# Down phases of a streaming encoder: nine adding transfers on the chip become VectorE sums, and the weights' adding transfers are reordered

## The chip, the cores and the metric

The kernel runs on one core of one Trainium2 chip. The metric is device time in microseconds of one execution; lower is better. Before the change three runs gave 2065.92, 2062.72 and 2064.92 us, median 2064.92 us. The engines are called PE (TensorE), DVE (VectorE), ACT (ScalarE), POOL (GpSimd) and SP (SyncE).

## The reference, cut to what matters

Two layers of an encoder over 512 prompt positions and 64 sample positions (576 together, `NT`), all float32. What the change touches is the last product of the four gated feed-forward halves:

```python
def ffn_half(x, g, wg, wu, wd):            # D_MODEL 1024, D_FF 2816
    h = rmsnorm(x, g)
    return x + 0.5 * ((jax.nn.silu(h @ wg) * (h @ wu)) @ wd)

def layer(h, ...):
    h = ffn_half(h, n1, w1g, w1u, w1d)     # phase 0 of layer 0, phase 2 of layer 1
    z = rmsnorm(h, nm) @ w_in              # "mixing": attention and so on
    ...
    h = h + m @ w_out
    h = ffn_half(h, n2, w2g, w2u, w2d)     # phase 1, phase 3
```

## The kernel before, in words

A "down phase" is the product `(...) @ wd` of one `ffn_half`, with its scaling and the addition to `h`. There are four, `ph` 0 to 3. Each value is split into a high part (ACT copies it to the fp32r type) and a low part (DVE subtracts the high part), and each product is three matmuls: high by high, low by high, high by low. The 2816 x 1024 weight matrix and the 2816 x 576 hidden matrix `hid` are each cut in 2 x 2 blocks, and instead of eight block products the phase makes seven (a Strassen scheme). The hidden's halves of 288 positions are named EARLY and LATE; its rows are 2 x 11 tiles of 128 (`KH` = 11). The seven products are the stages M2, M1, M7, M6, M5, M3, M4, in this order on PE. A stage has three groups n (4, 4 and 3 row tiles; n = 0 to 20), and a group has two units u (u = 0 to 41) of 256 output columns. A unit of a four-row group is 24 matmuls, a stage 132; M4 does both units' columns in another order, units 36 to 38 first and then 39 to 41.

Some stages need a sum of weight blocks. These are made by adding transfers: POOL issues a DMA with `accum_op=ALU.add` that adds rows from the weight in device memory onto a block already on the chip. The block `wz` (`down_block`) carries M1, M7, M6 and M3 one after another: SP loads it once for M1, and each later stage is one adding transfer per group, issued when the earlier stage's low parts of that group are made (`lows_made`). M5's weights are groups 12 to 14 in `wd` (`down_weights`): SP loads them, then POOL adds to them.

POOL's order in a phase (function `down` of POOL, L1001 to L1052): the three adds for M7 (L1008 through `add_to_block`), the three adds for groups 12 to 14, M6's first group, one transfer between tiles (`acc11 += acc_u`, L1012 through `add_part`), M6's other groups, a wait for "c11:scale" and `h += acc11`, M3's three groups, three transfers `hid LATE += hid far LATE` (M4's operand, "T4"), and then `acc21 += acc_u`, `h += acc21`, `acc22 += acc_u`, `h += acc22`, each behind a wait for DVE. The transfers between tiles on the chip are nine in a phase.

The order on every engine is written out by hand and each engine works it off in order. ACT (`down`, from L1236) makes the high part of each unit (L1224, `unit_high`, when the weight has landed and the ring slot is free: four slots, so PE must have used the unit four before) and of each group's operand (L1215, `part_high`), and copies products from PSUM (L1234, `keep_product`). DVE (`down`, L2394 on) makes the low parts (L2125 `unit_low`, L2119 `part_low`), the sums T3, T2 and T1 of the hidden (L2099 to L2107, `part_sum`), the output sums (L2132 `pair_sum`, L2138 `scale_sums`), and in M4 `pair_out` (L2146 to L2152) and `tile_out_of` (L2163, L2166). At the end of phases 0 and 2, DVE and ACT also make what mixing needs (L2078, L2084, L1091, L1096), ACT makes the first two weights of mixing (`high`, L1078) and POOL their low parts (L965); PE starts mixing with product `z:k` and then a sum of squares (L1610).

Of the kernel before, what the change touches and what calls it, by code (L numbers as in the profile page):

```python
# [92 lines left out]
T3_SUM, T2_SUM, T1_SUM = 0, 3, 6  # L93
COPIED_AT = (5, 6, 11, 12, 17, 17, 18, 18)
N_XSUMS = 9
M_STEPS = ["c11:scale", "u2:0", "u2:1", "c21:scale", "u4:0", "u4:1", "c22:scale",
# [305 lines left out]
def build(nc, a, outs):  # L402
    ctx = ExitStack()
    with ctx:
# [218 lines left out]
        t4_added = [sem(f"down_t4_added{g}") for g in range(GROUPS)]  # L623
        c11_added, c21_added, c22_added = sem("c11_added"), sem("c21_added"), sem("c22_added")
# [82 lines left out]
        def _(sp):  # L707
# [67 lines left out]
            def down(layer, w, weights):  # L775
# [26 lines left out]
                lows_made(sp, ph, 4)  # L802
                group(12, KH, second)
                lows_made(sp, ph, 6)
# [8 lines left out]
                for signal in t4_added:  # L813
                    sp.wait_ge(signal, 16 * (ph + 1))
# [134 lines left out]
        def _(pool):  # L949
# [51 lines left out]
            def down(layer, w, weights):  # L1001
# [8 lines left out]
                def add_part(dst, src, signal):  # L1010
                    stand_alone(pool)
                    nc.gpsimd.dma_start(dst[:, :, :], src[:, :, :], accum_op=ALU.add).then_inc(signal, 16)  # L1012

                def add_to_block(stage, k0, cols, groups=range(GROUPS)):

                    before = IN_Z[IN_Z.index(stage) - 1]
                    for g in groups:
# [21 lines left out]
                for g in range(GROUPS):  # L1039
                    rows = slice(4 * g, 4 * g + GROUP_K[g])  # L1040
                    pool.wait_ge(x_sum, N_XSUMS * ph + T2_SUM + g + 1)
                    pool.wait_ge(x_low, N_GROUPS * ph + g + 1)
                    add_part(hid[:, rows, LATE], hid[:, KH + rows.start:KH + rows.stop, LATE], t4_added[g])
                sums_made(pool, ph, "u2:1")
                pool.wait_ge(m_copied, len(COPIED_AT) * (ph + 1))
                add_part(acc21, acc_u, c21_added)
                sums_made(pool, ph, "c21:scale")
                add_part(h[:, 4:KD, LATE], acc21, c21_added)
                sums_made(pool, ph, "u4:1")
                add_part(acc22, acc_u, c22_added)  # L1050
                sums_made(pool, ph, "c22:scale")
                add_part(h[:, 4:KD, EARLY], acc22, c22_added)  # L1052
# [11 lines left out]
        def _(act):  # L1064
# [136 lines left out]
            def part_high(ph, n):  # L1201
# [4 lines left out]
                elif stage != M4:  # L1206
                    act.wait_ge(x_sum, N_XSUMS * ph + {M7: T3_SUM, M6: T2_SUM, M5: T1_SUM}[stage] + g + 1)
                if stage == M4:
                    act.wait_ge(t4_added[g], 16 * (ph + 1))
# [16 lines left out]
            def keep_product(ph, n):  # L1226

                dst, pp = ((acc11, 0), (acc11, 1), (acc_u, 0), (acc_u, 1), (acc22, 0), (acc21, 0), (acc22, 1), (acc21, 1))[n]
# [1637 lines left out]
```

## Time and profile before

| | |
|---|---|
| median of three runs | 2064.92 us |
| profiled execution, its own time | 2065.86 us |
| its span | 2064.1 us |
| PE busy | 1991.1 us, 96% |
| DVE busy | 1653.6 us, 80% |
| ACT busy | 1042.5 us, 51% |
| POOL busy | 460.9 us, 22% |
| DMA queue of POOL (q0) | 66.79 MB, 18.2% of 16 engines |
| DMA queue of SP (q1) | 171.68 MB, 26.7% of 16 engines |
| phases' matmuls from, to | 272 to 408, 894 to 1030, 1282 to 1419, 1905 to 2054 us |

All times of rows are microseconds from the span's start. A row of the timeline gives start, duration, engine, line, operation, tiles, count, and in brackets the engine's idle time before it with what ended it. "PEclk" is the granted clock of TensorE as a share of 2.4 GHz: 0.50 is 1.2 GHz. POOL rows that issue a DMA give the issuing; the landing is seen at the instruction that waits for it.

### The profile page before, as it was taken

The page shows a single profiled execution, that of the slowest core. Times are in us where ns is not written, and L with a number is a line of the kernel's source. Part 1 is how long each engine was busy: PE and PEld are TensorE (multiplying, and loading weights), DVE is VectorE, ACT ScalarE, POOL GpSimd, SP SyncE. Part 2 cuts the span into 40 slices and gives each one's busy share as a digit, 9 for nine tenths or more (in the row PEclk, how much of TensorE's full clock was granted, in tenths as well). Part 3 has the DMA queues.
Part 4 walks back from the last instruction along what each step waited for, and adds up shares of the span by engine and source line. Part 5 has one row for each costly group of instructions (what it writes and reads, how often), then busy time and mean ns, then how long its engine had stood idle before and what let it go on. Part 6 is the DMA issues. An engine that isn't in the chain of part 4 may idle for free. (4 is left out here: it accounts for less than half of the span.)

```text
span 2064.1 us, 39923 instructions
## 1 busy us (share of the span) xinstructions
PE 1991.1 (96%) x14990; PEld 1933.3 (94%) x14990; DVE 1653.6 (80%) x2307; ACT 1042.5 (51%) x1787; POOL 460.9 (22%) x302
## 2 busy tenths in 40 slices
PE   9999998899999999998999999898999999999987
PEld 7999998899889999998999999898987899999987
DVE  7999985856667999985799999667567599999666
ACT  6544454564646544454564444455545464444453
POOL 1222212142112222212112221222411122221220
PEclk9999999999999999999999999999999999999998
DMA  4323389552112323279623233993321123233992
GB/s 133 103 82 101 102 231 202 117 125 66 34 54 82 99 85 102 92 232 203 146 83 102 82 101 127 255 215 81 89 58 44 62 74 99 93 101 98 269 197 73
DMA packets 223473, 242.12 MB, mean 117 GB/s; under 512 B 36096, under 2 KB 175104, under 8 KB 223360
## 3 DMA queue, kind: packets, MB, share of 16 engines
q1 hardware_dynamic: 184064, 171.68, 26.7%
q0 software_dynamic: 37184, 66.79, 18.2%
q10 hardware_dynamic: 2112, 2.10, 0.3%
q8 instruction: 77, 1.26, 0.2%
q14 instruction: 36, 0.29, 0.0%
HBM read 216.28 MB, written 3.62 MB: 107 GB/s over the span
## 5 line engine op out<-in xcount | busy, mean ns | idle before, releaser
L1644 PE MATMUL pair<-t_parts,chunk_high 128*128 128x288 f32 x4480 | 893.9, 296 | 2.3 <-issue 1.7
L1644 PEld LDWEIGHTS pair<-t_parts,chunk_high 128*128 128x128 f32 x4480 | 719.9, 189 | 4.0 <-DVE chunk_low L2209 3.7
L1644 PE MATMUL pair<-t_parts,chunk_low 128*128 128x288 f32 x2240 | 661.9, 295 | 0.0
L1780 PE MATMUL pair<-down_operand,w_high 128*128 128x288 f32 x2112 | 429.5, 299 | 37.5 <-DVE down_operand L2119 37.5
L1644 PEld LDWEIGHTS pair<-t_parts,chunk_low 128*128 128x128 f32 x2240 | 421.7, 188 | 0.0
L1130 ACT ACTIVATE chunk_high<-chunk_sum 128x512 fp32r<-128x512 f32 x320 | 199.5, 631 | 380.3 <-DVE chunk_sum L2197 184.7
L971 POOL TENSOR_TENSOR chunk_low<-set_raw,chunk_high 128x512 fp32r<-128x512 f32 x160 | 228.7, 1439 | 716.1 <-ACT chunk_high L1130 716.1
L1780 PEld LDWEIGHTS pair<-down_operand,w_high 128*128 128x128 f32 x2112 | 344.7, 191 | 39.4 <-DVE down_operand L2119 39.4
L1780 PE MATMUL pair<-down_operand,w_low 128*128 128x288 f32 x1056 | 314.7, 298 | 0.0
L2209 DVE TENSOR_TENSOR chunk_low<-chunk_sum,chunk_high 128x512 fp32r<-128x512 f32 x320 | 207.1, 689 | 7.8
L1780 PEld LDWEIGHTS pair<-down_operand,w_low 128*128 128x128 f32 x1056 | 202.2, 191 | 0.0
L965 POOL TENSOR_TENSOR w_low<-raw,w_high 128x1024 fp32r<-128x1024 f32 (+1 forms) x46 | 114.6, 2495 | 346.3 <-ACT w_high L1078 346.3
L2125 DVE TENSOR_TENSOR w_low<-down_block,w_high 128x1024 fp32r<-128x1024 f32 (+1 forms) x96 | 107.0, 1132 | 91.2 <-ACT w_high L1224 91.2
L1224 ACT ACTIVATE w_high<-down_block 128x1024 fp32r<-128x1024 f32 (+1 forms) x96 | 93.9, 982 | 109.3 <-DMA down_block<-in_w_down_dram 70.1
L1130 ACT ACTIVATE chunk_high<-set_raw 128x512 fp32r<-128x512 f32 x240 | 145.8, 620 | 0.0
L1215 ACT ACTIVATE down_operand<-hidden 128x1152 fp32r<-128x1152 f32 (+1 forms) x72 | 78.0, 1083 | 85.4 <-PE pair L1780 74.7
L2119 DVE TENSOR_TENSOR down_operand<-hidden,down_operand 128x1152 fp32r<-128x1152 f32 (+1 forms) x72 | 90.3, 1254 | 34.1 <-ACT down_operand L1215 34.1
L1593 PE MATMUL pair<-x_high,w_high 128*128 128x288 f32 x448 | 100.0, 306 | 7.3 <-POOL w_low L965 7.3
L1149 ACT ACTIVATE outputs<-outputs 128x576 f32<-128x576 f32 x88 | 59.3, 687 | 87.4 <-DVE outputs L2278 87.3
L1593 PE MATMUL pair<-x_high,w_low 128*128 128x288 f32 x448 | 97.5, 300 | 0.0
L1593 PE MATMUL pair<-x_low,w_high 128*128 128x288 f32 x448 | 97.4, 300 | 0.0
L1008 POOL DMA_DIRECT2D down_block<-in_w_down_dram x36 | 48.5, 1348 | 211.2 <-DVE w_low L2125 167.5
(297 smaller groups left out, 3398.7 us busy)
## 6 DMA issues: line engine op xcount, KB each, us to landing
set_raw<-in_w_gate_dram SPq DMA_DIRECT2D x44, 1024.0 KB, 5.3
set_raw<-in_w_up_dram SPq DMA_DIRECT2D x43, 1024.0 KB, 5.3
down_block<-in_w_down_dram POOLq DMA_DIRECT2D x24, 1024.0 KB, 11.2
down_weights<-in_w_down_dram SPq DMA_DIRECT2D x20, 1024.0 KB, 11.4
raw<-in_w_in_dram SPq DMA_DIRECT2D x20, 512.0 KB, 3.9
down_weights<-in_w_down_dram SPq DMA_DIRECT2D x12, 768.0 KB, 4.8
down_block<-in_w_down_dram POOLq DMA_DIRECT2D x12, 768.0 KB, 10.3
down_block<-in_w_down_dram SPq DMA_DIRECT2D x8, 1024.0 KB, 8.1
```

Source lines behind the costliest of these rows:

```text
L965: nc.gpsimd.tensor_tensor(**low_of(s, slot_size(s))).then_inc(low_ready, 1)
L971: nc.gpsimd.tensor_tensor(out=cl[:, j], in0=set_raw[b][:, :, int(j == A12), 0:P], in1=ch[:, j].bitcast(F32), op=ALU.subtract).then_inc(low ...
L1130: nc.scalar.activation(ch[:, j], src, ACT.Copy).then_inc(chunk_high, 1)
L1149: nc.scalar.activation(g, g, ACT.Silu).then_inc(silu_done, 1)
L1215: nc.scalar.activation(parts_of(n)[0], hid[:, tiles, cols], ACT.Copy).then_inc(x_high, 1)
L1224: nc.scalar.activation(ring_part(wh, u), src, ACT.Copy).then_inc(w_high, 1)
L1593: mm = nc.tensor.matmul(ps[p][:, half, 0:HALF], w, x[:, half * HALF:(half + 1) * HALF], start=first and k == 0 and q == 0, stop=last and k ...
L1644: mm = nc.tensor.matmul(out, c[:, j, p, :], tr[p // 2][:, seat(p), x, t, :], start=p == 0 and n == 0, stop=p == KP - 1 and n == 2)
L1780: mm = nc.tensor.matmul(out, wt, x[:, k, :], start=g == 0 and k == 0 and i == 0, stop=g == GROUPS - 1 and k == GROUP_K[g] - 1 and i == 2)
L2119: nc.vector.tensor_tensor(low, hid[:, tiles, cols], high.bitcast(F32), ALU.subtract).then_inc(x_low, 1)
L2125: nc.vector.tensor_tensor(ring_part(wl, u), src, ring_part(wh, u).bitcast(F32), ALU.subtract).then_inc(w_low, 1)
L2209: nc.vector.tensor_tensor(cl[:, j], src, ch[:, j].bitcast(F32), ALU.subtract).then_inc(low_by_dve, 1)
```

## The change

The nine transfers between tiles go. In their place DVE makes sums: T4 (three parts, `hid LATE += hid far LATE`), and for each of c11, c21 and c22 a ":sum" and an ":add". acc21 no longer starts as a copy of a product by ACT but is written as acc_u + acc22, so two of ACT's eight copies a phase go. POOL's list of a phase is then M7, M6, groups 12 to 14, M3. SP issues the loads of groups 12 to 14 only after all three adds for M7 have landed. DVE makes c11:sum before unit 18, c11:add before unit 20, the T4 parts before unit 21, group 12 and group 15, c21:sum before unit 28, c21:add before unit 30, c22:sum before unit 34, c22:add after unit 38, and unit 38 now comes before the first `pair_out`. At the end of phases 0 and 2, ACT makes mixing's first weight at m = 4 instead of 6 and the second at m = 6 instead of 7.

```diff
@@ SP, down
+                lows_made(sp, ph, 6)
+                for signal in wz_added:
+                    sp.wait_ge(signal, 16 * (3 * ph + 1))
                 group(12, KH, second)
-                lows_made(sp, ph, 6)
                 group(13, KH, second)
                 group(14, KH, second)
...
-                for signal in t4_added:
-                    sp.wait_ge(signal, 16 * (ph + 1))
+                sp.wait_ge(x_sum, N_XSUMS * (ph + 1))
                 group(20, 0, second)
@@ POOL, down
                 add_to_block(M7, KH, second)
+                add_to_block(M6, 0, second)
                 for n in (12, 13, 14):
...
-                add_to_block(M6, 0, second, [0])
-                pool.wait_ge(m_copied, len(COPIED_AT) * ph + 4)
-                add_part(acc11, acc_u, c11_added)
-                add_to_block(M6, 0, second, [1, 2])
-                sums_made(pool, ph, "c11:scale")
-                add_part(h[:, 0:4, LATE], acc11, c11_added)
                 add_to_block(M3, 0, first)
-                for g in range(GROUPS):
...
-                    add_part(hid[:, rows, LATE], hid[:, KH + rows.start:KH + rows.stop, LATE], t4_added[g])
...
-                add_part(acc21, acc_u, c21_added)
...
-                add_part(h[:, 4:KD, EARLY], acc22, c22_added)
@@ ACT, down_to_mixing
+                    if m == 4:
+                        high(layer, ZIN)
                     if m == 6:
-                        high(layer, ZIN)
-                    if m == 7:
                         high(layer, ZIN + 1)
@@ DVE, part_sum
+                else:
+                    dve.wait_ge(x_sum, N_XSUMS * ph + T2_SUM + g + 1)
+                    ins = nc.vector.tensor_tensor(hid[:, rows, LATE], hid[:, rows, LATE], b11, ALU.add)
@@ DVE, new
+            def more_sums(ph, name):
+                if name == "c11":
+                    dve.wait_ge(m_copied, len(COPIED_AT) * ph + 4)
+                else:
+                    sums_made(dve, ph, {"c21": "u2:1", "c22": "u4:1"}[name])
+                    dve.wait_ge(m_copied, len(COPIED_AT) * (ph + 1))
+                dst, add = {"c11": (acc11, acc11), "c21": (acc21, acc22), "c22": (acc22, acc22)}[name]
+                nc.vector.tensor_tensor(dst[:, :, :], acc_u[:, :, :], add[:, :, :], ALU.add).then_inc(m_sum, 1)
+            def add_sums(ph, name):
+                part, cols, tiles = {...}[name]
+                sums_made(dve, ph, f"{name}:scale")
+                nc.vector.tensor_tensor(h[:, tiles, cols], part[:, :, :], h[:, tiles, cols], ALU.add).then_inc(m_sum, 1)
@@ DVE, down
-                    elif n == 8:
+                    elif n == 7:
+                        more_sums(ph, "c11")
+                    elif n == 9:
                         scale_sums(ph, "c11")
-                    elif n == 14:
+                        add_sums(ph, "c11")
+                    elif n == 12:
+                        more_sums(ph, "c21")
+                    elif n == 13:
                         scale_sums(ph, "c21")
+                        add_sums(ph, "c21")
+                    elif n == 15:
+                        more_sums(ph, "c22")
...
                 part_low(ph, 20)
+                unit_low(ph, 38)
+                add_sums(ph, "c22")
                 pair_out(ph, 0)
-                unit_low(ph, 38)
                 pair_out(ph, 1)
```

## Rows read from the trace of the kernel before

**Rows 1.** The page, part 1: engine, busy us and share, instructions.
```profile
PE 1991.1 (96%) x14990; PEld 1933.3 (94%) x14990; DVE 1653.6 (80%) x2307; ACT 1042.5 (51%) x1787; POOL 460.9 (22%) x302
```
**Rows 2.** Waits of PE, whole span: who waited for whom, total us, times, longest.
```profile
PE pair L1780 <- DVE down_operand L2119: 37.5, 8, 8.7
PE pair L1593 <- POOL w_low L965: 7.3, 2, 3.7
PE pair L1780 <- DVE w_low L2125: 6.7, 6, 1.5
```
**Rows 3.** Timeline of PE: the longest pause of each down phase.
```profile
333.27 0.85 PE L1780 MATMUL pair<-down_operand,w_high 128*128 128x288 f32 x2 [8.34 <-DVE down_operand L2119]
...
954.96 0.85 PE L1780 MATMUL pair<-down_operand,w_high 128*128 128x288 f32 x2 [8.39 <-DVE down_operand L2119]
...
1343.30 0.85 PE L1780 MATMUL pair<-down_operand,w_high 128*128 128x288 f32 x2 [8.53 <-DVE down_operand L2119]
...
1966.52 0.85 PE L1780 MATMUL pair<-down_operand,w_high 128*128 128x288 f32 x2 [8.73 <-DVE down_operand L2119]
```
**Rows 4.** Timeline of ACT, phase 0, the wait under that pause.
```profile
328.67 1.06 ACT L1224 ACTIVATE w_high<-down_block 128x1024 fp32r<-128x1024 f32 x1 [13.14 <-DMA down_block<-in_w_down_dram]
```
**Rows 5.** Timeline of POOL, phase 0: issues before and after.
```profile
300.49 4.46 POOL L1008 DMA_DIRECT2D down_weights<-in_w_down_dram  x3
307.12 1.31 POOL L1008 DMA_DIRECT2D down_block<-in_w_down_dram  x1 [2.16 <-issue]
...
336.22 1.31 POOL L1012 DMA_DIRECT2D h<-down_c  x1 [17.64 <-DVE down_c L2138]
```
**Rows 6.** Windows: stretch, length, busy (count) by engine, PEclk, DMA share, GB/s.
```profile
290.00:294.00 4.00, 4.00 (x32) 4.00 (x31) 4.00 (x4) 3.94 (x5) 1.45 (x1) 1.00 1.07 376
...
300.00:325.00 25.00, 24.93 (x188) 24.68 (x186) 13.56 (x12) 9.94 (x11) 9.71 (x8) 1.00 1.13 206
```
**Rows 7.** Windows after the pause of each phase, for the granted clock.
```profile
333.00:339.00 6.00, 5.73 (x30) 5.73 (x31) 3.89 (x4) 2.40 (x5) 2.62 (x2) 0.66 1.13 205
955.00:961.00 6.00, 6.00 (x34) 6.00 (x35) 3.57 (x3) 2.60 (x4) 2.62 (x2) 0.72 1.13 204
1343.00:1349.00 6.00, 5.70 (x29) 5.70 (x30) 3.92 (x4) 2.26 (x5) 2.62 (x2) 0.63 1.13 203
1966.00:1973.00 7.00, 6.48 (x30) 6.49 (x31) 4.13 (x4) 2.62 (x6) 2.65 (x2) 0.57 1.07 191
```
**Rows 8.** DMA issues, all four phases: count, KB each, us to landing.
```profile
down_c<-down_u POOLq DMA_DIRECT2D x12, 576.0 KB, 17.4
...
hidden<-hidden POOLq DMA_DIRECT2D x8, 576.0 KB, 15.1
```
**Rows 9.** Groups by line and form: count, busy us, mean ns.
```profile
L2099 DVE TENSOR_TENSOR hidden<-hidden 128x1152 f32<-128x1152 f32 x8 | 10.8, 1352 | 0.0
```
**Rows 10.** Windows of DVE alone, phase 0: M6 to M3, and M4.
```profile
342.00:385.00 43.00, 29.95 (x29) 1.00 1.06 214
385.00:410.00 25.00, 24.51 (x34) 1.00 0.15 25
```
**Rows 11.** Timeline of DVE, phase 0: operand of group 19, unit 40, collision.
```profile
386.70 1.35 DVE L2119 TENSOR_TENSOR hidden_parts<-hidden,hidden_parts 128x1152 fp32r<-128x1152 f32 x1
...
399.69 1.22 DVE L2125 TENSOR_TENSOR w_low<-down_weights,w_high 128x1024 fp32r<-128x1024 f32 x1
...
409.74 2.49 DVE L2166 TENSOR_TENSOR h<-down_c,h 128x288 f32<-128x288 f32 x1
```
**Rows 12.** Timeline of POOL at the end of phase 0.
```profile
409.58 2.33 POOL L965 TENSOR_TENSOR w_low<-raw,w_high 128x1024 fp32r<-128x1024 f32 x1 [22.05 <-ACT w_high L1078]
```
**Rows 13.** Timeline of PE: mixing's sum of squares.
```profile
420.86 1.24 PE L1610 MATMUL pair<-sq_sum,mean_d 128*128 128x288 f32 x4 [0.66 <-DVE sq_sum L2084]
```
**Rows 14.** Windows: around a pause of 1.5 us, and after one of 3.6 us.
```profile
390.00:395.00 5.00, 3.46 (x27) 3.22 (x26) 4.75 (x8) 2.02 (x3) 0.00 (x0) 1.00 0.29 46
412.00:416.00 4.00, 3.94 (x18) 3.97 (x19) 2.26 (x4) 2.98 (x4) 1.36 (x1) 0.57 0.60 133
```

More of the change, by code:

```diff
@@ L92 @@
 W_LOAD_OF = {0: 1, 2: 1, 12: 3, 13: 2, 14: 1, 18: 1, 19: 3, 20: 1}
[L93 to L96, printed above, removed]
+T3_SUM, T2_SUM, T1_SUM, T4_SUM = 0, 3, 6, 9
+COPIED_AT = (5, 6, 11, 12, 17, 18)
+N_XSUMS = 12
+M_STEPS = ["c11:sum", "c11:scale", "c11:add", "u2:0", "u2:1", "c21:sum", "c21:scale", "c21:add", "u4:0", "u4:1", "c22:sum", "c22:scale", "c22:add",
            "c12:0", "c12:scale0", "c12:1", "c12:scale1", "tile:0", "tile:1", "tile:2", "tile:3"]
@@ L1008, in add_to, with add_to_block @@
                     nc.gpsimd.dma_start(dst, src, accum_op=ALU.add).then_inc(signal, 16)
[L1010 to L1014, printed above, removed]
+                def add_to_block(stage, k0, cols):
                     before = IN_Z[IN_Z.index(stage) - 1]
-                    for g in groups:
+                    for g in range(GROUPS):
                         rows = GROUP_K[g]
@@ L1293, in down_to_gate_up @@
                         square_part(m, slice(0, NT), m)
-                    act.wait_ge(c22_added, 32 * (ph + 1))
+                    sums_made(act, ph, "c22:add")
                     for m in range(4, KD):
@@ L2103, in part_sum @@
                     ins = nc.vector.scalar_tensor_tensor(out=b11, in0=b12_, scalar=-1.0, in1=b11, op0=ALU.mult, op1=ALU.subtract)
-                else:
+                elif i < T4_SUM:
                     dve.wait_ge(x_low, N_GROUPS * ph + GROUPS * M7 + g + 1)
@@ L2130, in pair_sum @@
                 used_units(dve, ph, 2 * GROUPS * stage + 5 + pp)
[L2131 removed]
+                sums_made(dve, ph, {"u2": "c11:sum", "u4": "c21:sum"}[name])
                 nc.vector.tensor_tensor(part, halves(pp + 2 * (stage % 2)), part, ALU.add).then_inc(m_sum, 1)
+            def more_sums(ph, name):
+                if name == "c11":
+                    dve.wait_ge(m_copied, len(COPIED_AT) * ph + 4)
+                else:
+                    sums_made(dve, ph, {"c21": "u2:1", "c22": "u4:1"}[name])
+                    dve.wait_ge(m_copied, len(COPIED_AT) * (ph + 1))
+                dst, add = {"c11": (acc11, acc11), "c21": (acc21, acc22), "c22": (acc22, acc22)}[name]
+                nc.vector.tensor_tensor(dst[:, :, :], acc_u[:, :, :], add[:, :, :], ALU.add).then_inc(m_sum, 1)
             def scale_sums(ph, name):
                 part, cols, sign = {"c11": (acc11, LATE, 0.5), "c21": (acc21, LATE, -0.5), "c22": (acc22, EARLY, -0.5)}[name]
[L2137 removed]
+                sums_made(dve, ph, f"{name}:sum")
                 nc.vector.scalar_tensor_tensor(out=part[:, :, :], in0=part[:, :, :], scalar=sign, in1=rms[:, cols].unsqueeze(1).broadcast_to([P, 4, HALF]),
                                                op0=ALU.mult, op1=ALU.mult).then_inc(m_sum, 1)
+            def add_sums(ph, name):
+                part, cols, tiles = {"c11": (acc11, LATE, slice(0, 4)), "c21": (acc21, LATE, slice(4, KD)), "c22": (acc22, EARLY, slice(4, KD))}[name]
+                sums_made(dve, ph, f"{name}:scale")
+                nc.vector.tensor_tensor(h[:, tiles, cols], part[:, :, :], h[:, tiles, cols], ALU.add).then_inc(m_sum, 1)
             def pair_out(ph, pp):
@@ L2144, in pair_out @@
                 used_units(dve, ph, 2 * GROUPS * M3 + 5 + pp)
-                dve.wait_ge(c22_added, 32 * ph + 16)
+                sums_made(dve, ph, "c22:sum")
                 nc.vector.tensor_tensor(part, halves(2 + pp), part, ALU.add).then_inc(m_sum, 1)
@@ L2150, in pair_out @@
                 sums_made(dve, ph, f"c12:scale{pp}")
-                dve.wait_ge(c11_added, 32 * (ph + 1))
+                sums_made(dve, ph, "c11:add")
                 nc.vector.tensor_tensor(h[:, 2 * pp:2 * pp + 2, EARLY], part, h[:, 2 * pp:2 * pp + 2, EARLY], ALU.add).then_inc(h_ready, 2)
@@ L2160, in tile_out_of @@
                     dve.wait_ge(tile_done, 2 * ph + p // 2 + 1)
-                for signal in (c21_added, c22_added):
-                    dve.wait_ge(signal, 32 * (ph + 1))
+                sums_made(dve, ph, "c22:add")
                 nc.vector.scalar_tensor_tensor(out=part, in0=ps[p // 2][:, p % 2, 0:HALF], scalar=0.5, in1=rms[:, LATE],
@@ L2498, in down_to_gate_up @@
                     for m in range(4, KD):
-                        dve.wait_ge(c22_added, 32 * (ph + 1))
+                        sums_made(dve, ph, "c22:add")
                         y_part(m, EARLY)
```

26 lines of the change are left out of this document (5 added, 21 removed).

## The prediction

> **What bounds the kernel now.** I read the page's busy shares first: PE is busy 96% of the span, DVE 80% [rows 1]. So PE sets the end, and a change can only pay by taking away its pauses or its half-speed stretches. The waits of PE come next: 37.5 us for the operand's low part in eight pauses, 7.3 us at mixing's first weight in two, 6.7 us for low parts of weights in six [rows 2]. PE's timeline places them: one pause of 8.3 to 8.7 us in each of the four phases, together 8.34 + 8.39 + 8.53 + 8.73 = 34.0 us, all at M6's first group (in phase 0 it ends at 333.27) [rows 3]; the other four of the eight share 3.5 us.
>
> The engine named there, DVE, is only the last link. ACT, which makes the high part of M6's first weights (unit 18), sat 13.14 us until 328.67 for the DMA of `down_block` [rows 4]. POOL's timeline says why it was late: that adding transfer was issued at 307.12, straight behind three adding transfers for groups 12 to 14 issued from 300.49 [rows 5], which PE wants one stage later. Windows give the speed of that queue: 206 GB/s with the DMA engines at a share above 1 from 300 to 325, against 376 GB/s at 290 to 294, when SP's plain loads run [rows 6]. At 206 GB/s a block of 1024 KB (1.05 MB) takes 5.1 us, one of 768 KB 3.8, a set of three groups 14.0. Counting back from 328.6, three groups and M6's first need 19.1 us: the queue began them at 309.5, when M7's had just landed. The transfers run one behind the other, and M6 waits for M5's.
>
> **Part 1: the order of the adding transfers.** Without groups 12 to 14 ahead of it, M6's first group is issued at the same 307.1 (it waits for low parts whose time PE's progress sets) and lands about 307.1 + 1.3 (its issue) + 5.1 = 313.5 if nothing else runs. Beside it now run SP's loads of groups 12 to 14, moved behind M7's landing: 2.88 MB at 376 GB/s is 7.7 us. If they all go first, from 309.5 on, it lands at 309.5 + 7.7 + 5.1 = 322.3. PE finishes M7 at 333.27 − 8.34 = 324.9; ACT and DVE need 1.1 + 1.2 us before, so the limit is 322.5. So even the bad end fits, by 0.2 us. The following ones, from that bad end, land at 327 and 331 (M6), 336, 341, 345 (groups 12 to 14), 350, 355, 359 (M3). Needed: a stage is 132 matmuls and 188 of them fill 24.93 us [rows 6], so 17.5 us a stage and 6.4 a four-row group: 329 and 335 for M6, 340, 346, 353 for groups 12 to 14, 357 and later for M3. Nothing in the chain is late, and 3 to 13 us are spare. POOL itself is never behind: it no longer waits, as it did 17.64 us before issuing at 336.22 [rows 5], for DVE's scaling. The gain is 34.0 us of pauses.
>
> The pause also lowers PE's clock. After it the granted clock averages 0.66 over 6 us, 0.72 over 6, 0.63 over 6 and 0.57 over 7 [rows 7]. With 0.5 (1.2 GHz) as the low level, that is 4.1, 3.4, 4.4 and 6.0 us at the low level; less the part that lies before PE resumes (0.3, 0, 0.3, 0.5), 16.8 us of work at half speed, which lose half: 8.4 us. I take all of it as regained; bounds 0, if another pause in its place does the same, and 8.4.
>
> **Part 2: nine transfers less.** Six of 576 KB (three `down_c`, three `h`) and three for the hidden (576, 576, 432 KB) [rows 8]: 5040 KB, 25 us of the saturated queue per phase. Nothing of it is on PE's path itself once M6 is on time, except through the small pauses: PE's other four operand waits, 3.5 us, come at group 16, where the `pair_sum` of M5's result stood behind the transfers for c21. Those go.
>
> **Part 3: what DVE takes over.** The T4 sums and the six sums of c11, c21, c22 are all SBUF additions, eight of 128 x 1152 and one of 128 x 864. The nearest row is the T3 sum, 1352 ns [rows 9]: at most 8 x 1.35 + 1.05 = 11.9 us per phase, 47.5 us in four. That is more than the whole gain above, so what matters is where it lies. From M6's middle to M3's end DVE is busy 29.95 of 43 us, in M4 24.51 of 25 [rows 10]. So the eight that lie before M4 fall where DVE has room. The tightest place is c11's scaling and adding before unit 20: operand of group 10 at 324.9 + 1.2 + 1.3 = 327.4, scale 328.7, add 330.0, unit 20 at 331.2; PE wants it at 324.9 + 6.4 = 331.3. It just fits; up to 0.3 us could be lost, taken as 0. The T4 parts before units 21 and groups 12 and 15 fit in DVE's waits for ACT.
>
> The ninth, c22:add, falls into M4, where DVE has no room. From the operand of group 19 to the end of unit 40 DVE works without a gap from 386.70 to 399.69 + 1.22 = 400.9 [rows 11], 14.2 us; now 15.5. The start follows the end of group 16 by 2.2 us (two copies of ACT, 1.1 each as in rows 4), and PE has 4.8 (group 17) + 8.8 (units 36 to 38, both halves) + 1.6 (half of unit 39) = 15.2 us of work from there to unit 40. So PE will wait 2.5 us at unit 40. In exchange unit 38 comes before `pair_out`, and the pause of 1.5 us there, longest of the six of 6.7 us in all [rows 2], goes. Per phase that is a loss of up to 1.35 less the waits for the c22 transfer that vanish: I take 0.8, 3.1 us in four, against the 3.5 us of part 2. Together 0.4 gained.
>
> **Part 4: mixing's first weights earlier.** Before, PE waited 7.3 us in two phases for POOL's low part [rows 2], which starts at 409.58 [rows 12]; after the pause in phase 0 the clock averages 0.57 over 4 us [rows 14], so another 1.7 us is lost. The weight now comes some 7 us sooner. But PE then meets the next wait: the sum of squares started at 420.86, and PE already waited 0.66 us for it [rows 13]. This chain between ACT and DVE is not shortened, so most of the regained time turns into waiting there. And the moved POOL subtraction falls into DVE's full stretch: the DVE addition at 409.74, of 128 x 288, took 2.49 us, while POOL's instruction ran from 409.58 to 411.91 [rows 11, 12]; a quarter of the 1352 ns for 1152 columns would be 0.34, so some 2 us were held. It held DVE. Moved, it can hold unit 41 and the squares. Bounds per phase: 5 us gained (pause and clock), 2 lost. I take 1 gained, 2 us in two phases, near the low end since the sum of squares is the row that follows.
>
> Here a rule speaks against the change. The Trainium skill (SBUF — State Buffer, Who interferes with whom) says that a DVE instruction with two SBUF inputs and a GpSimd instruction that reads SBUF exclude each other, and the one that issued second blocks fully until the first is done. By that rule the moved subtraction blocks a low part each time unless DVE issued first. The 2.49 us row agrees with it. By the rule alone, part 4 would give about 2 us less per phase, 2025 instead of 2021.
>
> **The sum.** 34.0 + 8.4 + 0.4 + 2 = 44.8 us. The profiled execution took 2065.86 us for a span of 2064.1, so 2021.1; it lies 0.9 above the median of the runs, within their spread of 3.2. I say 2021.
>
> **Rivals.**
> *The clock falls in M4 instead.* The new 2.5 us pause at unit 40 comes in each phase. A pause of 1.5 us at 391.9 left the clock at 1.00 [rows 14], the 3.6 us one lowered it; 2.5 lies between. If it falls, each phase works 3.4 to 6.8 us at half speed (the stretches in rows 7 and 14), losing 1.7 to 3.4 us, 7 to 14 in all; with 5 us of collisions of part 4 the time is 2033 to 2040. For it: the pause is sure. Against it: only one pause of this length.
>
> *The transfer wait moves instead of going.* The loads of groups 12 to 14 used to be done before the adds began, and now share the DMA engines with M6's adds. If sharing slows the adds more than one behind the other, M6's or M5's first group is late again by, say, half of the old pause: 17 us of pauses and 4 of clock lost, 2042. For it: only 0.2 us spare in the bad case. Against it: the bad case is already all loads first.
>
> The Trainium skill (DMA: Bandwidth & Descriptors, Issuing engines are not separate DMA queues) says that DMAs of all issuing engines run on the same 16 DMA engines and interleave. By that rule M6's add lands between the two ends, at 314 to 322, and the sum stays.
>
> *DVE becomes the bound* (the other side). If the sums do not fit in the gaps because each sits in front of a low part PE waits for, all 47.5 us come onto PE's path, plus 2 us of collision twice: 2065.9 − 44.8 + 47.5 + 4 = 2073. It decides from about 11 of the 11.9 us per phase on the path. For it: DVE is at 98% in M4 and unit 20 has 0.1 us. Against it: 13 us idle in the 43 before M4, where most of the sums go.
>
> *The change does not do what it says*, since the pause comes from the low parts that release M6's transfer and not from the queue: then it stays, 2062 to 2067. Against it: issue at 307.1 and landing at 328.6.
>
> **Chances.** Forecast 0.70 (its own range 2012 to 2031), clock in M4 0.15, moved transfer wait 0.07, DVE the bound 0.05, no effect 0.03. The measurement can tell about 0.2% (4 us) from no change. The first three are faster; of DVE's and of no effect a part is within 0.2%: faster 0.92, same 0.03, slower 0.05. The range for 8 in 10 runs from 2012 (part 4 gives its 5 us twice) to 2040 (clock and collisions at their ends).
>
> **What would show it.** PE's pause before M6 gone, ACT not waiting for `down_block` at unit 18, the clock at 1.00 there. DVE with 36 additions more. A pause of about 2.5 us at unit 40 in each M4, none at unit 38; mixing's start right behind M4 and then a wait at the sum of squares. A pause before unit 18 or 24 ended by a DMA would prove part 1 wrong, pauses ended by DVE low parts in M6 to M3 part 3, a low clock in M4 the clock's.

## The result, and the profile after

Four runs of the changed kernel gave a median of 2050.63 us (2049.45 to 2051.04), four of the kernel before 2064.74 (2062.72 to 2065.92): ratio 0.9932, 95% interval 0.9915 to 0.9949. The change is a gain of 14 us where 44 were forecast. The profiled execution took 2050.47 us for a span of 2048.7, against 2065.86 before: 15.4 us.

The first part of the profile's page and PE's waits: who waited for whom, total us, times, longest. Lines are those of the changed kernel: L1754 is the down product, L1567 mixing's first product and L1584 its sum of squares; on DVE L2096 makes an operand's low part, L2102 a unit's, L2052 that of mixing's operand (`x_low`).

```profile
PE 1989.7 (97%) x14990; PEld 1931.1 (94%) x14990; DVE 1690.8 (83%) x2343; ACT 1038.4 (51%) x1779; POOL 419.6 (20%) x266
...
PE pair L1754 <- DVE down_operand L2096: 13.7, 4, 3.6
PE pair L1754 <- DVE w_low L2102: 11.6, 12, 2.7
PE pair L1584 <- DVE sq_sum L2058: 9.0, 2, 4.6
...
PE pair L1567 <- DVE x_low L2052: 3.9, 4, 1.1
```

DVE has the 36 additions more. The four pauses of 8.3 to 8.7 us [rows 2, 3] are gone, but the operand's line still has four, and three others have grown: low parts of weights from 6.7 us [rows 2] to 11.6, the squares from under 1 us each [rows 13] to 4.6, and mixing's operand, on which PE did not wait before, to 3.9. PE's timeline places the four:

```profile
346.84 0.53 PE L1754 MATMUL pair<-down_operand,w_high 128*128 128x288 f32 x2 [3.59 <-DVE down_operand L2096]
...
966.91 0.53 PE L1754 MATMUL pair<-down_operand,w_high 128*128 128x288 f32 x2 [3.52 <-DVE down_operand L2096]
...
1349.67 0.53 PE L1754 MATMUL pair<-down_operand,w_high 128*128 128x288 f32 x2 [3.22 <-DVE down_operand L2096]
...
1969.56 0.85 PE L1754 MATMUL pair<-down_operand,w_high 128*128 128x288 f32 x2 [3.37 <-DVE down_operand L2096]
```

They lie one stage later, in front of M5's first group. ACT's row, and DVE's up to PE's resumption, show the chain in phase 0:

```profile
341.93 1.06 ACT L1198 ACTIVATE w_high<-down_weights 128x1024 fp32r<-128x1024 f32 x1 [6.59 <-DMA down_weights<-in_w_down_dram]
```
```profile
343.02 1.23 DVE L2102 TENSOR_TENSOR w_low<-down_weights,w_high 128x1024 fp32r<-128x1024 f32 x1 [6.22 <-ACT w_high L1198]
344.17 1.35 DVE L2084 TENSOR_TENSOR hidden<-hidden 128x1152 f32<-128x1152 f32 x1
345.43 1.35 DVE L2096 TENSOR_TENSOR down_operand<-hidden,down_operand 128x1152 fp32r<-128x1152 f32 x1
```

ACT sat idle 6.59 us for group 12's weights, whose add landed at 341.9. DVE sat idle 6.22 us too, and then did a moved T4 part (L2084) *behind* that wait and ahead of the operand PE stood for: 1.3 of the 3.6 us. POOL's timeline says why the add landed late:

```profile
317.60 1.26 POOL L1006 DMA_DIRECT2D down_block<-in_w_down_dram  x1 [4.07 <-issue]
319.83 1.31 POOL L1006 DMA_DIRECT2D down_weights<-in_w_down_dram  x1 [0.97 <-DMA down_weights<-in_w_down_dram]
327.97 1.28 POOL L1006 DMA_DIRECT2D down_weights<-in_w_down_dram  x1 [6.83 <-DMA down_weights<-in_w_down_dram]
```

POOL now waits for SP's own loads: that of group 13 landed only at 327.9. Before, the three adds went out as one block at 300.49 [rows 5]. SP issues four loads in one go, not three, and the windows of that stretch (length, busy by engine, PEclk, DMA share, GB/s) give the mixed traffic:

```profile
309.17 5.18 SPq L784 DMA_DIRECT2D down_weights<-in_w_down_dram  x4
```
```profile
305.00:310.00 5.00, 5.00 (x40) 5.00 (x39) 5.00 (x5) 3.40 (x5) 1.31 (x1) 1.00 0.73 126
310.00:315.00 5.00, 5.00 (x40) 5.00 (x39) 3.81 (x4) 2.65 (x5) 1.28 (x1) 1.00 1.10 211
315.00:325.00 10.00, 10.00 (x77) 10.00 (x77) 7.88 (x7) 3.99 (x5) 2.57 (x2) 1.00 1.07 279
325.00:340.00 15.00, 14.77 (x111) 14.56 (x110) 10.23 (x9) 6.76 (x8) 6.48 (x5) 1.00 1.10 261
340.00:350.00 10.00, 6.41 (x40) 6.18 (x39) 6.98 (x7) 6.12 (x6) 0.00 (x0) 0.87 1.13 209
350.00:360.00 10.00, 10.00 (x74) 10.00 (x73) 8.86 (x9) 3.58 (x4) 0.00 (x0) 0.96 1.12 225
```

From 310 on the DMA engines are saturated (a share above 1). The last two windows show the clock's price behind the pause: 0.87 and 0.96 over 10 us each, with 0.5 as the low level 3.4 us at it, of which half is lost. The end of phase 0, first PE, then DVE and POOL:

```profile
396.77 0.54 PE L1754 MATMUL pair<-hidden_parts,w_high 128*128 128x288 f32 x2 [2.21 <-DVE w_low L2102]
405.09 0.53 PE L1567 MATMUL pair<-x_high,w_high 128*128 128x288 f32 x2 [0.87 <-DVE x_low L2052]
...
412.01 0.53 PE L1567 MATMUL pair<-x_high,w_high 128*128 128x288 f32 x2 [1.08 <-DVE x_low L2052]
...
417.71 2.29 PE L1584 MATMUL pair<-sq_sum,mean_d 128*128 128x288 f32 x4 [4.64 <-DVE sq_sum L2058]
```
```profile
398.23 2.96 DVE L2052 SCALAR_TENSOR_TENSOR x_low<-h,gains,x_high 128x576 fp32r<-128x576 f32 x1
...
407.69 2.53 DVE L2158 TENSOR_TENSOR h<-down_c,h 128x288 f32<-128x288 f32 x1
```
```profile
397.40 3.17 POOL L963 TENSOR_TENSOR w_low<-raw,w_high 128x1024 fp32r<-128x1024 f32 x1 [58.21 <-ACT w_high L1053]
407.52 2.38 POOL L963 TENSOR_TENSOR w_low<-raw,w_high 128x1024 fp32r<-128x1024 f32 x1 [6.95 <-ACT w_high L1053]
```

PE starts mixing 7 us sooner than before (405.09 against 412.06, which had a pause of 3.62) and gives 3.8 of the 7 back before the squares (417.71 against 420.86, [rows 13]), which then also run at half speed, four matmuls in 2.29 us against 1.24.

### The profile page after: what moved, and what is told of

It reads as the page before. It is cut to its first block, busy times and chain, and to the rows that moved or that the text cites. A ratio compares the mean times of both kernels' runs of the same rounds, so it can differ in the third digit from the quotient of the medians.

```text
span 2048.7 us, 39879 instructions
## 1 busy us (share of the span) xinstructions
PE 1989.7 (97%) x14990; PEld 1931.1 (94%) x14990; DVE 1690.8 (83%) x2343; ACT 1038.4 (51%) x1779; POOL 419.6 (20%) x266
## 3 DMA queue, kind: packets, MB, share of 16 engines
HBM read 216.28 MB, written 3.62 MB: 107 GB/s over the span
## 4 chain that ended last, share of the span: by engine, by line
PE 79%; DMA 8%; DVE 7%; ACT 3%; issue 2%; DVEq 0%; SPq 0%; ACTq 0%; POOLq 0%
PE pair L1618 43%; PE pair L1567 14%; PE pair L1754 13%; DMA down_weights<-in_w_down_dram 6%; DMA down_block<-in_w_down_dram 2%; PE pair L1660 1%; PE pair L1908 1%; PE pair L1888 1%; DVE t_parts L2236 1%; DVE w_low L2102 1%; PE pair L1899 1%; PE pair L1894 1%; DVE x_low L2052 1%; PE pair L1931 1%; PE pair L1916 1%
## 5 line engine op out<-in xcount | busy, mean ns | idle before, releaser
L1754 PE MATMUL pair<-down_operand,w_high 128*128 128x288 f32 x2112 | 427.7, 298 | 14.6 <-DVE down_operand L2096 13.7
L1754 PEld LDWEIGHTS pair<-down_operand,w_high 128*128 128x128 f32 x2112 | 343.0, 190 | 16.4 <-DVE down_operand L2096 14.6
L1754 PE MATMUL pair<-down_operand,w_low 128*128 128x288 f32 x1056 | 313.5, 297 | 0.0
L1754 PEld LDWEIGHTS pair<-down_operand,w_low 128*128 128x128 f32 x1056 | 201.3, 191 | 0.0
L2096 DVE TENSOR_TENSOR down_operand<-hidden,down_operand 128x1152 fp32r<-128x1152 f32 (+1 forms) x72 | 90.3, 1254 | 34.6 <-ACT down_operand L1189 34.4
L2102 DVE TENSOR_TENSOR w_low<-down_block,w_high 128x1024 fp32r<-128x1024 f32 (+1 forms) x96 | 106.9, 1130 | 10.1 <-ACT w_high L1198 9.5
L1567 PE MATMUL pair<-x_high,w_high 128*128 128x288 f32 x448 | 99.9, 305 | 3.9 <-DVE x_low L2052 3.9
L2102 DVE TENSOR_TENSOR w_low<-down_weights,w_high 128x1024 fp32r<-128x1024 f32 (+1 forms) x68 | 76.3, 1125 | 26.6 <-ACT w_high L1198 26.6
L1567 PE MATMUL pair<-x_low,w_high 128*128 128x288 f32 x448 | 96.8, 298 | 0.0
L1567 PE MATMUL pair<-x_high,w_low 128*128 128x288 f32 x448 | 96.7, 298 | 0.0
```

The costliest lines, as they stand in the source:

```text
L1567: mm = nc.tensor.matmul(ps[p][:, half, 0:HALF], w, x[:, half * HALF:(half + 1) * HALF], start=first and k == 0 and q == 0, stop=last and k ...
L1754: mm = nc.tensor.matmul(out, wt, x[:, k, :], start=g == 0 and k == 0 and i == 0, stop=g == GROUPS - 1 and k == GROUP_K[g] - 1 and i == 2)
L2096: nc.vector.tensor_tensor(low, hid[:, tiles, cols], high.bitcast(F32), ALU.subtract).then_inc(x_low, 1)
L2102: nc.vector.tensor_tensor(ring_part(wl, u), src, ring_part(wh, u).bitcast(F32), ALU.subtract).then_inc(w_low, 1)
```

## The experiments

Ten kernels ran; each ratio is to the kernel before on the same chip (median 2064.92 us for the first four, 2065.7 for the next four, 2063.61 for the last two). An interval is some 0.0017 to either side, so two ratios less than about 0.0023 (5 us) apart are not clear of noise. That holds for early_loads against each of second_weight_late, early_loads_mixing_before and early_loads_c22_ahead, and for combo against combo_unit40 (though in each pair the four runs of the faster one all lie below those of the other). There the waits and the clock of the profiled executions have to carry the reading.

| kernel | median us | ratio, 95% interval |
|---|---|---|
| order_only | 2078.92 | 1.0061, 1.0044 to 1.0078 |
| sums_only | 2070.46 | 1.0025, 1.0014 to 1.0035 |
| early_loads | 2028.89 | 0.9825, 0.9809 to 0.9842 |
| mixing_as_before | 2044.76 | 0.9905, 0.9888 to 0.9921 |
| late_group18 | 2036.65 | 0.9861, 0.9845 to 0.9878 |
| second_weight_late | 2027.41 | 0.9819, 0.9802 to 0.9835 |
| combo | 2018.73 | 0.9778, 0.9762 to 0.9795 |
| combo_unit40 | 2015.07 | 0.9759, 0.9743 to 0.9775 |
| early_loads_mixing_before | 2025.64 | 0.9814, 0.9798 to 0.9830 |
| early_loads_c22_ahead | 2023.87 | 0.9806, 0.9790 to 0.9823 |

**early_loads**: the changed kernel, with SP's loads where they were.

```diff
@@ SP, down, in the changed kernel
-                lows_made(sp, ph, 6)
-                for signal in wz_added:
-                    sp.wait_ge(signal, 16 * (3 * ph + 1))
+                lows_made(sp, ph, 4)
                 group(12, KH, second)
+                lows_made(sp, ph, 6)
```

> The changed kernel with SP's loads of groups 12 to 14 put back to where they were (after low parts 4 and 6, no wait for M7's adds). Theory (late plain loads): PE's pause of 3.2 to 3.6 us before M5 goes in all four phases, with the low clock behind it (3.4 us at half speed, 1.7 us lost each): 4 x 5.2 = 21 us less than the changed kernel's 2050.6, 2030 us. Rival (the adding queue is the limit): M7's and M6's adds land as late as the early loads push them, the pause stays 2 to 4 us: 2045 to 2052 us.

Hit. The moved loads and their wait, a few lines of SP, were worth 21.7 us. POOL's issues for groups 12 to 14 are again one block, and the window in which the changed kernel paused has neither pause nor low clock:

```profile
317.60 4.46 POOL L1005 DMA_DIRECT2D down_weights<-in_w_down_dram  x3
```
```profile
340.00:350.00 10.00, 10.00 (x77) 10.00 (x77) 8.57 (x10) 5.04 (x6) 0.00 (x0) 1.00 1.13 206
```

**late_group18**: the changed kernel, with only the fourth of those loads, group 18's (1024 KB, wanted in M4), behind group 12's add.

```diff
@@ SP, down, in the changed kernel
                 used_units(sp, ph, 2)
+                sp.wait_ge(wd_added[0], 16 * (ph + 1))
                 group(18, 0, second)
```

> The changed kernel, SP's load of group 18 (1024 KB) put behind the add for group 12. Theory (plain loads take engine time from the adds one for one; this load, 2.8 us, was left out of my landing time): the pause before M5 shrinks from 3.6 to under 1 us and the clock stays at 1.00 behind it: 2050.6 - 4 x (2.8 + 1.7) = 2033 us. Rival (the interleaving itself is slow, whichever load it is): the pause stays over 2.5 us, 2046 to 2051 us.

14 us of the 21.7 come back with it: 3.7 us short of the 2033 expected, and far from the rival's 2046. Its PE and ACT rows:

```profile
343.45 0.54 PE L1755 MATMUL pair<-down_operand,w_high 128*128 128x288 f32 x2 [0.92 <-DVE down_operand L2097]
```
```profile
338.54 1.06 ACT L1199 ACTIVATE w_high<-down_weights 128x1024 fp32r<-128x1024 f32 x1 [4.03 <-DMA down_weights<-in_w_down_dram]
```

This run is 0.72 us ahead of the changed kernel at M7's issues (299.32 against 300.04), so the add came 341.93 − 0.72 − 338.54 = 2.7 us sooner, and 1024 KB at 376 GB/s [rows 6] is 2.8. The pause fell by the same 2.7, and a pause of 0.92 left the clock at 1.00 (344 to 360). So for 2.7 us of queue the four pauses before M5 shrank to 0.80 to 1.12 us, 3.7 in all, and the three slow stretches behind them went (phase 1 had none). Pauses of 0.7 us in M3 are new.

**order_only**: the kernel before, with only POOL's adds for groups 12 to 14 behind M6's.

```diff
@@ POOL, down, in the kernel before
                 add_to_block(M7, KH, second)
-                for n in (12, 13, 14):
...
                 add_to_block(M6, 0, second, [0])
                 pool.wait_ge(m_copied, len(COPIED_AT) * ph + 4)
                 add_part(acc11, acc_u, c11_added)
                 add_to_block(M6, 0, second, [1, 2])
+                for n in (12, 13, 14):
...
```

> The kernel before with one edit: POOL's three adding transfers for groups 12 to 14 go behind M6's three. The nine transfers between tiles stay, and SP's loads of groups 12 to 14 stay early, at 277 to 294 us. Theory (late plain loads cost the changed kernel its pause before M5): PE's 8.3 us pause before M6 goes and none comes before M5, since the adds for groups 12 to 14 land at about 332, 337 and 341; the pauses of 0.5 to 1.6 us at group 16 stay. Four times 8.5 plus 8.4 us of clock: 2065 - 42 = 2023 to 2030 us. Rival (the queue of adding transfers is itself too slow for M6 and M5 in this order, early loads or not): a pause of 3 to 4 us before M5 as in the changed kernel, 2045 to 2052 us.

A miss. M6's pause went as expected, and one of 12.9 to 15.0 us came at group 16. PE's waits, then PE, DVE and POOL in phase 0:

```profile
PE pair L1780 <- DVE down_operand L2119: 55.9, 4, 15.0
```
```profile
379.99 0.61 PE L1780 MATMUL pair<-down_operand,w_high 128*128 128x288 f32 x1 [14.07 <-DVE down_operand L2119]
```
```profile
374.85 1.36 DVE L2138 SCALAR_TENSOR_TENSOR down_c<-down_c,rms 128x1152 f32<-128x1152 f32 x1 [16.29 <-DMA down_c<-down_u]
```
```profile
337.24 4.45 POOL L1012 DMA_DIRECT2D hidden<-hidden  x3
344.08 0.91 POOL L1012 DMA_DIRECT2D down_c<-down_u  x1 [2.38 <-DVE down_u L2132]
```

The transfer for c21, issued at 344.08, landed 31 us later, behind M3's adds and the three hidden transfers. DVE waits for it in its fixed order, and with DVE PE's operand. The queue finished this transfer hardly later than before: there DVE went on behind it at 372.09, after 2.71 us, and in both kernels the DMA share is above 1 from 310 to 370. That fits a queue whose whole work up to c21 sets the time: the wait that M6 no longer takes comes out at group 16.

**sums_only**: early_loads, with POOL's adds for groups 12 to 14 ahead of M6's as in the kernel before; the nine sums stay on DVE.

```diff
@@ POOL, down, in early_loads
                 add_to_block(M7, KH, second)
-                add_to_block(M6, 0, second)
                 for n in (12, 13, 14):
                     ...
+                add_to_block(M6, 0, second)
```

> The changed kernel with both orders as before: SP's early loads, and POOL's adds for groups 12 to 14 ahead of M6's. Left of the change are the nine DVE sums and mixing's earlier weights. Theory (the order alone removes the M6 pause): the pause before M6 is back at 7.5 to 8.5 us; the small pauses at group 16 are gone, M4 has a pause of 2.2 to 2.7 us at unit 40, the clock falls as before: 2058 to 2066 us. Rival (the removed transfers freed the queue enough by themselves): the pause before M6 is under 4 us, 2040 to 2050 us.

The pause before M6 is there unchanged (8.33 us in phase 0, 33.8 in four), since the sums take nothing from the queue ahead of M6's add. What is left is a loss of 5.5 us, in which mixing's earlier weights are counted (2.3 to 5.9 us by the runs below), so that the sums by themselves cost 0 to 3. The clock shows where: behind the new pause at unit 40 it fell in all four phases (0.79 over 8 us each: 3.4 us at half speed, 1.7 lost), behind the kernel before's pause at unit 38 in none. So neither half pays alone (+14.0 and +5.5 us), and both together take off 36.0: the order clears the head of the queue, the sums clear its tail.

**mixing_as_before**: the changed kernel, with mixing's first two weights at m = 6 and 7 again.

```diff
@@ ACT, down_to_mixing, in the changed kernel
-                    if m == 4:
-                        high(layer, ZIN)
                     if m == 6:
+                        high(layer, ZIN)
+                    if m == 7:
                         high(layer, ZIN + 1)
```

> The changed kernel with mixing's first two weights made by ACT at m = 6 and 7 again. Theory (the move only shifts PE's wait from the first weight to the sum of squares, and the long wait there lowers the clock): PE waits 3 to 4 us at mixing's first product and under 1 us at the sum of squares; the time within 3 us of 2050.6 either way. Rival (the moved subtraction of POOL, 3.2 us during which a DVE instruction took 2.96 us, costs more than the earlier start gives): faster by 3 to 6 us, 2045 to 2048 us.

The rival's side: 5.9 us faster (0.0027 by the ratios). PE's rows of phase 0:

```profile
406.76 0.50 PE L1567 MATMUL pair<-x_high,w_high 128*128 128x288 f32 x2 [2.12 <-POOL w_low L963]
...
415.85 1.24 PE L1584 MATMUL pair<-sq_sum,mean_d 128*128 128x288 f32 x4 [0.95 <-DVE sq_sum L2058]
```

From M4's end (a pause's end less the pause) the squares' matmuls start 13.5 us on in the changed kernel (417.71 − 404.22) and 11.2 here (415.85 − 404.64), 12.4 in the kernel before (420.86 − 408.44). In all three PE waits for the squares, whenever the first weight comes.

**second_weight_late**: early_loads with the second weight alone at m = 7. It asked whether the second subtraction, which held the last output tile's addition (407.69, 2.53 us), is the whole loss.

```diff
@@ ACT, down_to_mixing, in early_loads
-                    if m == 6:
+                    if m == 7:
                         high(layer, ZIN + 1)
```

> The changed kernel with SP's early loads, mixing's first weight at m = 4 (as changed) and the second at m = 7 (as before). Theory (the 6 us come from PE's long wait at the sum of squares, whose chain POOL's second subtraction held for 2 us at the last output tile): the chain ends 2 us sooner per phase, the wait there is 2.6 us and the clock does not fall: 4 to 7 us less than early_loads' 2028.9, 2022 to 2025 us. Rival (the first subtraction, which held a DVE instruction 2.96 us inside M4, is the one that costs): within 2 us of 2028.9.

Only 1.5 us, within noise: the rival's side. The squares then start 11.5 us behind M4's end (410.42 − 398.96) against 12.1 in early_loads, but PE still idles 4.90 us there and drops its clock behind it: the time taken off mixing's start is waited out at the squares.

**early_loads_mixing_before**: both weights back at m = 6 and 7, with early loads (the mixing diff above).

> early_loads with mixing's first two weights made where they were before (m=6 and m=7 of the last stage); c22:add stays in its place. It splits the 10.2 us that lie between early_loads (2028.9) and the version with three edits (2018.7). Theory A: the early subtractions cost the same whether the loads are late or early, since they hold an addition of VectorE's in M4 and put the squares' chain late: 5.9 us gained as in mixing_as_before, so 2023, with mixing's start again waiting some 3.6 us for GpSimd's low part and the squares under 1 us. Rival B: from early_loads to combo the stretch from mixing's start to the matmul behind the squares shrank by 0.2 us per phase only (13.8 to 13.6), so this edit alone gives 0 to 2 us, 2027 to 2029, and the rest of combo's gain came from c22 and the clock in M4.

Between the two, nearer B: 0.0011 by the ratios, 2.3 us. In phase 0 its waits are those of mixing_as_before (2.11 and 0.96 us); in phase 2 the squares wait 2.19. Mixing's earlier weights cost 2.3 us here and 5.9 in the changed kernel, and gain in neither; the smaller figure is within noise, and what makes them differ stays open.

**early_loads_c22_ahead**: early_loads with c22:add in the gap of 2 us that DVE has ahead of group 19's operand.

```diff
@@ DVE, down, in early_loads
+                add_sums(ph, "c22")
                 part_low(ph, 19)
...
                 unit_low(ph, 38)
-                add_sums(ph, "c22")
```

> early_loads with c22:add moved ahead of the operand of group 19, into a gap of VectorE's of 1.99 us, and nothing else. Theory A: the pause at unit 40 shrinks from 2.2 to 1.4 us (0.8 in each of four phases, 3.2 us) and the clock stays at 1.00 behind it where it fell in early_loads (0.83 over 10 us in three phases, some 1.4 to 1.7 us each, 4 to 5 us): 2021 to 2022. Rival B: only the 0.8 us of each pause: 2025.7. Rival C: what is regained in M4 is waited out at the squares: 2028.9.

Between A and B: 3.9 us by the ratios, 5.0 by the medians. The same pause at unit 40 in early_loads, the window behind it there, and the pause here:

```profile
390.63 0.53 PE L1753 MATMUL pair<-hidden_parts,w_high 128*128 128x288 f32 x2 [2.21 <-DVE w_low L2101]
```
```profile
391.00:395.00 4.00, 4.00 (x21) 4.00 (x20) 4.00 (x4) 0.19 (x1) 3.13 (x1) 0.57 0.00 0
```
```profile
389.22 0.53 PE L1753 MATMUL pair<-hidden_parts,w_high 128*128 128x288 f32 x2 [1.42 <-DVE w_low L2101]
```

The gain came by the clock. Over the 8 us behind unit 40's pause it is 0.79 in all four phases of early_loads and 1.00 in all four here, 1.7 us each; some of these 6.8 us is lost again behind a longer wait at the end. PE's waits did not shrink in sum: low parts of weights 7.5 us for 11.6, but mixing's operand 3.9 for 1.3 and the last phase's wait for ACT's squares 4.8 for 3.2. So A was right about the clock and C about the pauses.

**combo** is early_loads, mixing as before and c22:add ahead, the three diffs together. In **combo_unit40**, besides, DVE makes the low part of unit 40 directly behind `down(ph)`; in phases 1 and 3 DVE and ACT make their parts of units 40 and 41 earlier in the same way.

```diff
@@ DVE, down_to_mixing
                 down(ph)
+                unit_low(ph, 40)
                 lows(0)
                 lows(1)
                 tile_out_of(ph, 0)
                 square_of(0)
-                unit_low(ph, 40)
                 lows(2)
```

> The changed kernel with three edits: SP's loads of groups 12 to 14 early, mixing's first two weights at m = 6 and 7 as before, and c22:add moved from behind unit 38 to ahead of the operand of group 19, where DVE waited 2.0 us for ACT. Theory (the three losses add up: 21.7 us for the late loads, 5.9 for mixing, and in M4 the 1.3 us of the addition per phase): 2050.6 - 21.7 - 5.9 - 4 x 1.3 = 2018 us, the pause at unit 40 about 0.9 to 1.4 us. Rival (M4's end is set by the chain through the output tiles, not by unit 40): the pause at unit 40 shrinks but the time stays at 2050.6 - 27.6 = 2023 us.

> The kernel of the run before it, with the low parts of units 40 and 41 made by DVE right behind unit 39, ahead of the work for the next stage (in phases 1 and 3 ACT makes their high parts earlier too). Theory (DVE's order, not its load, makes PE pause at unit 40): no pause over 0.3 us at unit 40, 1 us less per phase than the run before, 2014 us. Rival (DVE is simply full in M4, the work put off is late for the next stage): PE's pauses move to mixing's operand, the sum of squares and the last phase's tokens; the time within 2 us of the run before.

Both times hit. For combo the sum was luck in part: it added 5.9 and 5.2 us for two edits that, made alone on early_loads, gave 2.3 and 3.9 by the ratios. In combo_unit40 the pauses did not do what was expected. PE's waits, and a row of phase 0:

```profile
PE pair L1566 <- POOL w_low L962: 7.3, 2, 3.7
...
PE pair L1753 <- DVE w_low L2101: 3.8, 6, 1.4
...
PE pair L1583 <- DVE sq_sum L2057: 1.7, 2, 1.0
```
```profile
390.63 0.53 PE L1753 MATMUL pair<-hidden_parts,w_high 128*128 128x288 f32 x2 [1.43 <-DVE w_low L2101]
```

This is unit 41: in phases 0 and 2 only unit 40's low part was moved, and combo's pause of 1.42 us moved on by one unit, with M4's end where it was (396.44 against 396.31). In phase 3 unit 40's 1.99 us went, but the wait for ACT's squares behind it grew from 4.79 to 6.55. What was gained is mainly phase 1's pause of 1.75 us and the 1.7 us of clock behind it.

It beats the changed kernel by 1.7% (0.9759 against 0.9932) and the kernel before by 2.4%.

## Why the prediction was wrong

The direction and the mechanism of part 1 held; three terms of the sum were mis-sized, and together they are the 29 us that are missing.

**Part 1, M6.** Right. M6's pauses and its slow stretches are gone: ACT made unit 18's high part at 317.35 without waiting for a DMA, and the clock is 1.00 from 305 to 340. The queue, and not the low parts, was the cause.

**Part 1, group 12: the step that failed.** "336 ... Needed ... 340 ... Nothing in the chain is late, and 3 to 13 us are spare." Measured in phase 0: landed 341.9, needed 338.3, late by 3.6. Landing was 5.6 us off (336.3 with the decimal). I had counted three plain loads; SP issued four, since group 18's follows group 14's at once (2.7 us, shown by late_group18). The other 2.9 is not taken apart by a run. The engines had some 1.7 us without traffic while SP waited for M7's adds (a share of 0.73 in 305 to 310), but nearly all of it lies ahead of 309.5, where my count began, so it explains little.

The need was 1.7 us earlier than I had it. From landing to PE go ACT's high part, DVE's low part, a T4 part and the operand, 4.9 us where I had 2.3; PE came 0.9 later than counted. The operand's low part, 1.3 us, I had left out altogether, though rows 3 and 4 show 4.6 us from ACT's start to PE's before M6 (328.67 to 333.27). The T4 part, another 1.3, I had put at nothing since the T4 parts "fit in DVE's waits for ACT". The wait was there, 6.22 us of it, but in front of the sum and not behind. That these 1.3 us belong to the pause is read from DVE's rows; no run moved the part.

Price: 13.7 us of pauses, and of the clock at half speed for 3.4, 0, 3.4 and 6.8 us in the four phases, half of it, 6.8 at most; early_loads measures the sum as 21.7. This is the rival "the transfer wait moves instead of going", to which I gave 0.07, with this place named. I had it at 2042, a loss of 21, which is about what it cost; what was wrong was to leave it out of the sum. My argument against it, "the bad case is already all loads first", had three loads where four came. For M6 the bad case was never met: its first add had landed by 317.35. With the 4.6 us counted the limit there was 320.3 and not 322.5, so the bad end of 322.3 would have been late, not in time "by 0.2 us".

**Part 2.** The four operand pauses at group 16 went. What I had missed is that the nine transfers are not a 3.5 us item but what makes part 1 possible: with them left in place the same order costs 14 us (order_only). I had costed the two parts separately; the two together are 36.0 + 14.0 + 5.5 = 55 us better than the sum of the two alone, which is more than the whole gain.

**Part 3.** The pauses at unit 40 were forecast as 2.5 us each and measured as 2.21, 2.53, 2.18 and 2.73; unit 20 "just fits" came out at 0.23. What I took as even (0.8 lost, four times, against group 16) misses the clock: the rival "the clock falls in M4" (0.15) came true in one of the four phases (0.79 over 1013 to 1021, so 3.4 us at half speed and 1.7 lost). The fall in phase 3, from 2026.8 on, lies behind a wait of 4.73 us for ACT's squares at 2024.3, which the kernel before has too (4.8). In the experiments the rival came true more often: behind unit 40 the clock fell in three phases of mixing_as_before and in all four of early_loads and sums_only.

**Part 4.** I took 2 us gained; measured a loss of 2.3 to 5.9. I had written that the gained time would turn into waiting at the squares, and still booked a gain. What the price contained: the POOL subtractions held two DVE instructions for 2.96 and 2.53 us, where the same ones take 0.81 and 0.46; the second was held before too (2.49, [rows 11]), so the first is the new one. The rule of the Trainium skill (SBUF — State Buffer, Who interferes with whom), that a DVE instruction with two SBUF inputs and a GpSimd one that reads SBUF exclude each other, agrees with these rows, and GpSimd's own instruction was lengthened as well, 3.17 us for 2.33 [rows 12], when it met a DVE instruction under way (a unit's low part, 397.36 to 398.31). By that rule alone I had worked out 2025, the nearer figure, and still priced it too low. The held additions feed the chain of squares (13.5 us behind M4's end for 11.2), and behind the pause of 4.6 us there the clock is low for 6.8 us in both phases, against 3.4 behind mixing_as_before's pause at the first weight.

**The sum, remade.** 44.8 − 20.5 (M5's pauses and clock) − 1.7 (clock in M4) − 7.9 (mixing, 5.9 lost for 2 gained) = 14.7; measured 15.4 in the profiled executions. So near a fit is partly luck, since the mixing term alone is uncertain by some 5 us.

**The rule on the DMA engines.** The Trainium skill (DMA: Bandwidth & Descriptors, Issuing engines are not separate DMA queues) says that all issuers' DMAs interleave on the same 16 engines. The trace agrees: SP's load of group 13, issued by 314, landed at 327.9, in the stretch in which M6's adds ran. I had used it for M6's add alone; for the loads it means that they too come late, and that POOL, which waits for each of them in order, issues the next add late.

## What to carry to other kernels

When a reorder takes one transfer out of a queue's way, follow the queue to its end with every issue in it, the plain loads that a moved wait releases in one burst included, and check the *next* consumer with its whole chain from landing to first matmul, not only the landing. A sum put into an idle engine is free only if it stands ahead of the wait that makes the engine idle: the T4 part behind such a wait came onto PE's path (read from DVE's rows, not tested by a run), and c22:add put ahead of one kept the clock up. Two edits on one queue are costed together: here each alone lost 5 to 14 us and both gained 36.

## What the runs showed of the hardware

Plain loads alone moved 376 GB/s and adding transfers alone 206 [rows 6]; side by side the same saturated DMA engines moved 261 to 279 (315 to 340 us above). The trace of the kernel before had the mixture too, from the load of group 19 on, and I had not read it:

```profile
360.00:370.00 10.00, 10.00 (x77) 10.00 (x77) 5.65 (x5) 5.19 (x6) 0.00 (x0) 1.00 1.14 245
```

The same length of pause did not have the same price in clock. Behind 2.21 us at unit 40 the granted clock stayed at 1.00 in the changed kernel's phase 0 and fell to the 1.2 GHz level for some 3.4 us in that of early_loads (0.57 over 4 us); 3.52 us before M5 in phase 1 left it at 1.00 (966 to 973), 3.59 in phase 0 did not. A pause of 1.75 us in phase 1's M4 was followed by 3.4 us at the low level in combo (0.79 over 998 to 1006) and by none in early_loads_c22_ahead, while one of 3.66 in combo's phase 2 left it at 1.00 (1388 to 1396). Behind 3.37 us before M5 in phase 3 it stayed low for 6.8. From 30 us to the end of the last M4, in all twelve traces, every fall had a pause of 1.75 us or more just ahead of it, and every pause of 4.3 us or more had a fall behind it. So a pause in between carries a price of 0, 1.7 or up to 3.4 us more that I can't forecast from its length. It may be why the edits did not add: mixing as before and c22:add ahead give 0.0011 and 0.0019 one by one on early_loads, and 0.0047 together, though noise could make up that gap. What decides it stays open.
